# Reordering plain chunks and seven-product groups in the down projections of a two-block transformer kernel

## The chip, the cores and the metric

The kernel runs on one core of one Trainium2 chip. The metric is device time in microseconds (us). The profile is one execution of the program on that core; its times are counted from the start of the span.

## The reference, cut to what matters

Two transformer blocks work in turn on x, 256 tokens of width 2048 in fp32. Each block normalises, projects into several attention or recurrent branches, gates and mixes them, projects out, and then runs a feed-forward layer of inner width 5632:

```python
v = rms_norm(h, norm_ffn[l])
h = h + (jax.nn.silu(v @ w_ffn_gate[l]) * (v @ w_ffn_up[l])) @ w_ffn_down[l]
```

The second block has the same layer with its own weights. Only the last product of it, by `w_ffn_down`, is touched here.

## The kernel before, in words

**Matmuls.** Every fp32 value is split into a high part (ScalarE copies it into the reduced fp32 type, `w_hi`) and a low part (VectorE subtracts, `w_lo`). One product of a 128x128 tile with a 128x512 weight tile is three matmuls on TensorE (PE): high by high, high by low, low by high. They are all recorded at L768, ScalarE's weight splits at L1194, VectorE's two-operand operations at L1674.

**The stream of weights.** SyncE loads weights in chunks of four 128x512 tiles (1 MB) into `raw` slots (L604 to L616). There are three slots; inside the down projections two more are used, which carry the name `group_raw`. A load waits until VectorE has finished with the chunk that had the slot before. A chunk is split in two halves of two tiles. ScalarE and VectorE split three halves ahead of PE (`split_ahead`, L1175 and L1682), into four buffers.

**Blocks.** A block is 512 output columns. Its two token tiles are accumulated in one of two PSUM pairs (`acc`), by turns. Before PE writes a block's first product it waits until VectorE has emptied the block that had this accumulator before (`open_acc`, L836). After a block's last product VectorE adds both token tiles to the residual `resid` (L1743 on), and this frees the accumulator.

**Pairs and groups.** The feed-forward layer is cut in two parts, of six and five blocks of the inner width (24 and 20 tiles). The down projection of a part is four blocks of output columns, j = 0 to 3, worked as two pairs: an even block and an odd one. Some of the products of a pair are done as seven-product groups: instead of eight tile products for a 2x2x2 piece, seven, with sums of the operands that are made beforehand (`group_raw` to `scratch_made` in memory, long before). So a pair's order is a string: E is a plain chunk of the even block, O one of the odd block, S a group of the pair. A plain chunk of four tiles has 24 matmuls. A group has 21, but it needs four tiles from `scratch_made` and three from `w_sums`: two loads and four splits. In a part of 20 tiles with five groups each block has ten plain tiles, so its third E and third O are chunks of two tiles, with 12 matmuls.

**Groups' results.** Four of the seven products gather in the four PSUM banks `misc`. After the last group of a pair, the task `sums_out` (L1510, L2203) spreads them: ScalarE copies one bank to `sum_out`, and VectorE does eight operations of 128x512: two sums and three additions to the even and the odd block's residual first (u2, r11, u3, u4, r21), then three more (r12 and two on r22).

**Where a pair is cut.** `add_pair` (L150) writes the order out. Everything up to the last E or S belongs to the even block; what is behind it belongs to the odd one:

```python
cut = 1 + max(even.order.rindex("E"), even.order.rindex("S"))
for i, kind in enumerate(even.order):
    to = even if i < cut else odd
```

So the even block is emptied after the pair's last group, and only the chunks behind it run on PE meanwhile. In the kernel's very last block two more waits stand before it is emptied (L1753, and `lanes.finish` in `residual`, L327): all eight operations of `sums_out` come first.

```python
if b is plan.blocks[-1] and b.lead:
    e.wait_ge(s["sums_added"], SUM_OUT("r22", b.pair))
```

**Other orders.** Between the steps of the stream each engine does one step of its waiting tasks (`Lanes.step`, L192): the turning of the hidden layer for the next stage, `sums_out`, and others. The last two DMAs of each output block (L638, L640) follow the last additions.

Three parts use groups: the first of block one (f1, part 0), and both of block two (f2, parts 0 and 1).

Of the kernel before, what the change touches and what calls it, by code (L numbers as in the profile page):

```python
# [24 lines left out]
HALF_KT = 2  # L25
RAW_SLOTS, MORE_SLOTS, PART_SLOTS = 3, 2, 4
AHEAD = 3
ORDERS = {"f1": (("SEOESOSSSESO", "EOESSSSSESOO"), ()),
          "f2": (("SEOESOSSSESO", "EOESSSSSESOO"), ("SEOESSSESOO", "EOESSSSESOO"))}
EPS = 1e-6  # L30
LAM_INIT = 0.8 - 0.6 * math.exp(0.0)
MASKED = -1e30
# [14 lines left out]
def groups_of(mark, part):  # L47

    return ORDERS[mark][part][0].count("S") if ORDERS[mark][part] else 0


def stream_plan():
# [11 lines left out]
    def ffn(mark, gate, up, down, left):  # L64
        blocks, block = [], 0
        for part, n in enumerate(FF_PARTS):
# [3 lines left out]
            for j in range(NB):  # L70
                blocks.append(Block(f"{mark}down{part}{j}", down, j, 4 * block + 2 * pairs, 4 * n - 2 * pairs, BW,
                                    f"{mark}hidden{part}", lead=2 * pairs,
                                    sums=pairs if pairs and j % 2 == 0 else None,
                                    order=ORDERS[mark][part][j // 2] if pairs else ""))
            block += n
# [220 lines left out]
def walk(plan, lanes, stream, evacuate, part):  # L296
# [6 lines left out]
    def task(name, *args):  # L303
        lanes.task(name, part(name.split(":")[0], *args))
# [36 lines left out]
    def ffn(mark, left, gain):  # L341
        block = 0
        for half, n in enumerate(FF_PARTS):
            if ORDERS[mark][half]:
                task(f"group_sums:{mark}{half}", f"{mark}hidden{half}")
# [12 lines left out]
            downs = [f"{mark}down{half}{j}" for j in range(NB)]  # L358
            if ORDERS[mark][half]:
                lanes.finish(f"group_sums:{mark}{half}")  # L360
# [60 lines left out]
class Memory:  # L421


    def __init__(self, nc, ctx):
# [26 lines left out]
        self.raw_slot = [self.raw[:, i, :] for i in range(RAW_SLOTS)] + more  # L451
        pairs = max(groups_of(mark, part) for mark in ORDERS for part in range(len(FF_PARTS)))
        assert pairs <= 8
# [2142 lines left out]
```

How the kernel before makes its waits and increments, by code:

```python
def sync_program(e, m, s, plan, dram, out):  # L601
# [2 lines left out]
    def load_chunk(c):  # L604
        name, b, k, n, cols = plan.chunks[c]
        slot, _, before = plan.chunk_at[c]
        left = plan.chunk_of[c].left
        if plan.more_first.get(left) == c:
            for g in plan.part_groups[left][-2:]:
                e.wait_ge(s[f"group_stored{g % 2}"], 16 * (g // 2 + 1))
        if before is not None:
            e.wait_ge(s["w_lo_done"], plan.last_half[before])
        if name == "scratch_made":
            e.wait_ge(s[f"group_stored{b % 2}"], 16 * (b // 2 + 1))
        e.dma_start(m.raw_slot[slot][:, 0:n * cols], dram[name][b, :, k * cols:(k + n) * cols]).then_inc(
            s[f"raw_landed{slot}"], 16)
# [9 lines left out]
            s[done], 16)  # L626
    for j in range(2, NB):
        tiles = slice(CHUNK_KT * j, CHUNK_KT * (j + 1))
        e.dma_start(m.xT[:, tiles, :], dram["xT"][:, tiles, :]).then_inc(s[f"xT_landed{j}"], 16)
        load_chunk(j)
    for c in range(NB, len(plan.chunks)):
        load_chunk(c)
    for j in range(NB):
        b = plan[f"f2down1{j}"]
        if b.sums:
            e.wait_ge(s["sums_added"], SUM_OUT("r21", b.pair))
        e.wait_ge(s["token0_done"], j + 1)
        e.dma_start(columns_of(out[0], j), columns_of(m.resid[:, 0, :], j)).then_inc(s["tokens_stored"], 16)
        e.wait_ge(s[f"acc_freed{b.slot}"], b.after)
        e.dma_start(columns_of(out[1], j), columns_of(m.resid[:, 1, :], j)).then_inc(s["tokens_stored"], 16)
    e.wait_ge(s["tokens_stored"], 16 * 2 * NB)
```

## Time and profile before

| what | us |
|---|---|
| median of 3 runs (2855.62 to 2856.9) | 2855.72 |
| profiled execution | 2855.49 |
| its span | 2853.7 |
| PE busy | 2847.0 (100%) |
| DVE (VectorE) busy | 2236.5 (78%) |
| ACT (ScalarE) busy | 1426.8 (50%) |
| mean DMA rate over the span | 231 GB/s |

PE's clock is granted at 1.00 throughout. A matmul's record lasts longer than the time until the next one starts, so a busy PE says little; whether PE loses time is read from the starts of its matmuls and from its waits.

### The profile page before, as it was taken

To read this page: it belongs to the slowest core of one execution; us is meant where nothing else is said; L and a number is where in the kernel's file an instruction comes from. 1 tells how busy PE (TensorE), PEld (TensorE's weight loads), DVE (VectorE), ACT (ScalarE), POOL (GpSimd) and SP (SyncE) were. 2 spreads that over 40 slices of the span, in tenths; PEclk is the share of its full clock that TensorE was granted. 3 is DMA by queue.
4 is the path that set the end of the run, shared out by engine and by line. 5 is a ranking of instruction groups with operands and counts; after the bars stand their busy time and mean duration, and the time that the engine had idled before them with its cause. 6 is when DMAs were issued, how large, how long until landed. Compare 5 with 4: busy or idle time off the path is not lost.

```text
span 2853.7 us, 32230 instructions
## 1 busy us (share of the span) xinstructions
PE 2847.0 (100%) x12714; PEld 2351.6 (82%) x12714; DVE 2236.5 (78%) x3139; ACT 1426.8 (50%) x1833; POOL 66.5 (2%) x115
## 2 busy tenths in 40 slices
PE   9999999999999999999999999999999999999999
PEld 7888888888888888888888888888888888888887
DVE  6887777788879877767787866576898887778877
ACT  5554455444544456554456665444454444554455
POOL 1000000000000000010001000000000000000000
PEclk9999999999999999999999999999999999999999
DMA  7555555555588868675555545555557986778966
GB/s 289 185 194 200 188 194 186 185 202 197 187 307 316 318 248 295 230 248 187 203 188 201 179 169 192 174 189 180 196 192 252 338 320 247 282 264 301 332 256 244
DMA packets 99096, 660.29 MB, mean 231 GB/s; under 512 B 11726, under 2 KB 11746, under 8 KB 25729
## 3 DMA queue, kind: packets, MB, share of 16 engines
q1 hardware_dynamic: 82224, 569.45, 57.2%
q10 hardware_dynamic: 12528, 76.08, 7.0%
q0 software_dynamic: 4192, 12.70, 1.3%
q8 instruction: 100, 1.64, 0.2%
q14 instruction: 52, 0.42, 0.0%
HBM read 620.42 MB, written 39.34 MB: 231 GB/s over the span
## 4 chain that ended last, share of the span: by engine, by line
PE 98%; DVE 1%; ACT 0%; issue 0%; DMA 0%; DVEq 0%; ACTq 0%
PE acc L768 93%; PE misc L768 5%; DVE w_lo L1674 0%; PE misc L773 0%; DVE heads_turned L1788 0%; ACT w_hi L1194 0%; DVE resid L1674 0%; DMA xT<-in_x_first 0%; ACT junk L1172 0%; DVE sum_out L1674 0%; ACT stage L1167 0%; DVE decay L1677 0%; DVE akT L1788 0%; DVE stats L2364 0%; DVEq L2426 0%
## 5 line engine op out<-in xcount | busy, mean ns | idle before, releaser
L1194 ACT ACTIVATE w_hi<-raw 128x1024 fp32r<-128x1024 f32 (+1 forms) x1014 | 1057.6, 1048 | 1064.0 <-PE acc L768 1023.0
L1674 DVE TENSOR_TENSOR w_lo<-raw,w_hi 128x1024 fp32r<-128x1024 f32 (+2 forms) x1016 | 1221.2, 1208 | 462.2 <-ACT w_hi L1194 454.6
L768 PE MATMUL acc<-w_hi,u_hi 128*128 128x512 f32 (+1 forms) x1472 | 581.2, 395 | 1.4 <-DVE w_lo L1674 1.1
L768 PE MATMUL acc<-w_hi,u_lo 128*128 128x512 f32 (+1 forms) x1472 | 571.0, 388 | 0.0
L768 PE MATMUL acc<-w_lo,u_hi 128*128 128x512 f32 (+1 forms) x1472 | 570.3, 387 | 0.0
L768 PE MATMUL acc<-w_hi,v_hi 128*128 128x512 f32 x1408 | 547.9, 389 | 0.0
L768 PE MATMUL acc<-w_hi,v_lo 128*128 128x512 f32 x1408 | 547.8, 389 | 0.0
L768 PE MATMUL acc<-w_lo,v_hi 128*128 128x512 f32 x1408 | 547.7, 389 | 0.0
L768 PEld LDWEIGHTS acc<-w_hi,u_hi 128*128 128x128 f32 x1472 | 276.9, 188 | 61.0 <-DVE w_lo L1674 3.5
L768 PEld LDWEIGHTS acc<-w_hi,u_lo 128*128 128x128 f32 x1472 | 276.7, 188 | 57.7
L768 PEld LDWEIGHTS acc<-w_lo,u_hi 128*128 128x128 f32 x1472 | 277.1, 188 | 55.3
L768 PEld LDWEIGHTS acc<-w_hi,v_hi 128*128 128x128 f32 x1408 | 264.3, 188 | 55.9 <-issue 0.9
L768 PEld LDWEIGHTS acc<-w_hi,v_lo 128*128 128x128 f32 x1408 | 264.3, 188 | 55.0
L768 PEld LDWEIGHTS acc<-w_lo,v_hi 128*128 128x128 f32 x1408 | 264.3, 188 | 54.7
L1788 DVE STREAM_TRANSPOSE spare<-silu 32x256 f32<-32x256 f32 x352 | 153.4, 436 | 5.7
L1674 DVE TENSOR_TENSOR w_lo<-group_raw,w_hi 128x1024 fp32r<-128x1024 f32 x85 | 93.4, 1116 | 33.4 <-ACT w_hi L1194 32.4
L1194 ACT ACTIVATE w_hi<-group_raw 128x1024 fp32r<-128x1024 f32 x85 | 80.7, 971 | 61.3 <-PE acc L768 53.2
L768 PE MATMUL acc<-w_hi,f1hidden_hi 128*128 128x512 f32 x280 | 108.9, 389 | 0.0
L768 PE MATMUL acc<-w_lo,f1hidden_hi 128*128 128x512 f32 x280 | 108.9, 389 | 0.0
L768 PE MATMUL acc<-w_hi,f1hidden_lo 128*128 128x512 f32 x280 | 108.9, 389 | 0.0
L768 PE MATMUL acc<-w_hi,m_hi 128*128 128x512 f32 x256 | 99.7, 389 | 0.1
L768 PE MATMUL acc<-w_lo,m_hi 128*128 128x512 f32 x256 | 99.6, 389 | 0.0
(334 smaller groups left out, 2946.9 us busy)
## 6 DMA issues: line engine op xcount, KB each, us to landing
raw<-in_w_gates SPq DMA_DIRECT2D x112, 1024.0 KB, 4.8
raw<-in_w_ffn_gate SPq DMA_DIRECT2D x88, 1024.0 KB, 6.8
raw<-in_w_ffn_up SPq DMA_DIRECT2D x88, 1024.0 KB, 5.1
raw<-in_w_in SPq DMA_DIRECT2D x66, 1024.0 KB, 4.8
raw<-in_w_ffn_down SPq DMA_DIRECT2D x44, 1024.0 KB, 4.9
group_raw<-in_w_sums ACTq DMA_DIRECT2D x34, 1024.0 KB, 7.1
scratch_made<-group_raw ACTq DMA_DIRECT2D x34, 1024.0 KB, 8.1
raw<-in_w_out SPq DMA_DIRECT2D x32, 1024.0 KB, 4.8
```

What stands on the lines that cost most here:

```text
L768: return e.matmul(o, w, x, start=start, stop=stop, skip_group_check=True)
L1194: e.activation(m.w_hi[:, n % PART_SLOTS, 0:tiles * cols], m.raw_slot[slot][:, o * cols:(o + tiles) * cols], ACT.Copy).then_inc(s["w_hi_don ...
L1674: return e.tensor_tensor(o, a, b, op)
L1788: mm = e.transpose(to[32 * f:32 * f + 32, :, :, i, :], squares[32 * i:32 * i + 32, :, :, f, :])
```

## The change

Only the four strings of each order are changed. The number of E, O and S in each is the same.

```diff
-ORDERS = {"f1": (("SEOESOSSSESO", "EOESSSSSESOO"), ()),
-          "f2": (("SEOESOSSSESO", "EOESSSSSESOO"), ("SEOESSSESOO", "EOESSSSESOO"))}
+ORDERS = {"f1": (("EOSEOSSSESSO", "EOEEOSSSSSSO"), ()),
+          "f2": (("EOSEOSSSESSO", "EOEEOSSSSSSO"), ("SOEESSSOESO", "EOOESSSSESO"))}
```

In the second string of the parts with six groups (f1 and f2, part 0) all six groups now stand in a row, where five did. The first string of these parts ended in one chunk behind the last group before, and still does. The other three ended in two, and now end in one. For f2's part 1 this last chunk is the third O, of two tiles and 12 matmuls.

## Rows read from the trace of the kernel before

**Rows 1.** The page: busy time, share of the span, instructions; the chain's engines.

```profile
PE 2847.0 (100%) x12714; PEld 2351.6 (82%) x12714; DVE 2236.5 (78%) x3139; ACT 1426.8 (50%) x1833; POOL 66.5 (2%) x115
PE 98%; DVE 1%; ACT 0%; issue 0%; DMA 0%; DVEq 0%; ACTq 0%
```

**Rows 2.** Whole span, PE's waits: engine and line, releaser, us, times, longest.

```profile
PE acc L768 <- DVE w_lo L1674: 1.1, 2, 0.7
PE misc L768 <- POOL minus_half L664: 1.1, 1, 1.1
PE misc L768 <- ACT prob2T L1167: 0.4, 1, 0.4
PE acc L768 <- DVE u_lo L1680: 0.2, 1, 0.2
```

**Rows 3.** Engines by stretch (f1 part 0, f2 part 0, f2 part 1): length, busy (instructions).

```profile
1030.00:1152.40 122.40, 122.40 (x542) 101.35 (x541) 100.26 (x110) 71.59 (x75) 1.68 (x3) 1.00 0.77 277
2407.50:2530.00 122.50, 122.50 (x542) 101.43 (x541) 100.44 (x110) 71.58 (x75) 0.00 (x0) 1.00 0.75 269
2747.50:2849.80 102.30, 102.30 (x451) 84.20 (x450) 86.00 (x99) 56.90 (x60) 0.00 (x0) 1.00 0.68 244
```

**Rows 4.** Chain of waits, from f1's last group on: start, us, what.

```profile
1140.43 121.04 PE acc L768 x534
```

**Rows 5.** Timeline of PE around the kernel's last group: start, us.

```profile
2836.86 0.39 PE L768 MATMUL misc<-w_hi,f2hidden_hi 128*128 128x512 f32 x1
...
2841.62 0.39 PE L768 MATMUL acc<-w_hi,f2hidden_hi 128*128 128x512 f32 x1
...
2846.84 0.39 PE L768 MATMUL acc<-w_hi,f2hidden_lo 128*128 128x512 f32 x1
2847.06 0.39 PE L768 MATMUL acc<-w_hi,f2hidden_hi 128*128 128x512 f32 x1
...
2849.55 0.39 PE L768 MATMUL acc<-w_hi,f2hidden_lo 128*128 128x512 f32 x1
```

**Rows 6.** Timeline of DVE to the end.

```profile
2842.30 1.23 DVE L1674 TENSOR_TENSOR w_lo<-group_raw,w_hi 128x1024 fp32r<-128x1024 f32 x1 [0.19 <-ACT w_hi L1194]
2843.44 1.28 DVE L1674 TENSOR_TENSOR resid<-acc,resid 128x512 f32<-128x512 f32 x2
2844.64 0.68 DVE L1674 TENSOR_TENSOR sum_out<-misc,sum_out 128x512 f32<-128x512 f32 x1
...
2848.94 0.69 DVE L1674 TENSOR_TENSOR resid<-resid,misc 128x512 f32<-128x512 f32 x1
2849.74 1.29 DVE L1674 TENSOR_TENSOR resid<-acc,resid 128x512 f32<-128x512 f32 x2
```

**Rows 7.** Timeline of SP's queue: the last output DMA.

```profile
2851.05 0.33 SPq L640 DMA_DIRECT2D out_tokens<-resid  x1
```

**Rows 8.** Timeline around an emptied block of 1029.9: DVE starts after PE's last matmul.

```profile
1029.88 0.39 PE L768 MATMUL acc<-w_hi,v_lo 128*128 128x512 f32 x1
1030.38 0.75 DVE L1680 SCALAR_TENSOR_TENSOR silu<-silu,stats,acc 128x512 f32<-128x512 f32 x1 [0.42 <-PE acc L768]
```

**Rows 9.** Timeline of PE and DVE, end of f2 part 1's first pair.

```profile
2790.62 0.39 PE L768 MATMUL acc<-w_hi,f2hidden_hi 128*128 128x512 f32 x1
...
2791.30 1.23 DVE L1674 TENSOR_TENSOR w_lo<-group_raw,w_hi 128x1024 fp32r<-128x1024 f32 x1 [0.19 <-ACT w_hi L1194]
2792.44 1.28 DVE L1674 TENSOR_TENSOR resid<-acc,resid 128x512 f32<-128x512 f32 x2
2793.64 2.35 DVE L1674 TENSOR_TENSOR w_lo<-group_raw,w_hi 128x1024 fp32r<-128x1024 f32 x2
```

**Rows 10.** Timeline of DVE, the evacuation between f1's two pairs.

```profile
1087.68 1.28 DVE L1674 TENSOR_TENSOR resid<-acc,resid 128x512 f32<-128x512 f32 x2
```

**Rows 11.** Engines by stretch in f1's second pair; the last two columns are DMA share and GB/s.

```profile
1107.00:1114.70 7.70, 7.70 (x36) 6.38 (x35) 5.27 (x6) 5.03 (x6) 0.00 (x0) 1.00 0.63 228
1114.70:1131.00 16.30, 16.30 (x74) 13.49 (x73) 14.56 (x15) 12.55 (x14) 0.00 (x0) 1.00 0.98 361
```

**Rows 12.** The load behind five groups: SP's issue, the time to landing, ACT's first use.

```profile
1119.67 0.33 SPq L615 DMA_DIRECT2D group_raw<-in_w_ffn_down  x1
...
group_raw<-in_w_ffn_down SPq DMA_DIRECT2D x1, 1024.0 KB, 7.0
...
1128.28 1.06 ACT L1194 ACTIVATE w_hi<-group_raw 128x1024 fp32r<-128x1024 f32 x1 [0.46 <-PE misc L768]
```

## The prediction

> **What bounds the kernel now.** I read the page's busy times and chain first, then who PE waited for, then the starts of PE's matmuls in the three stretches that the change touches, and last VectorE's timeline at the end. TensorE is 98% of the chain that ends last and 100% busy [rows 1]. Busy is no proof, since a matmul's record lasts 0.39 us and the next one starts after 0.227 [rows 5]. The waits are: over the whole span PE waited for another engine five times, 2.8 us in all, and none of it can be in the down projections, because their releasers are the first loads, the warm-up and an attention task, or DVE's `w_lo` twice [rows 2]. The pitch of the matmuls confirms it. In the run of 534 matmuls behind f1's last group one takes 121.04 / 534 = 0.2267 us [rows 4]. f1's two pairs have 540 matmuls (12 groups of 21, 12 chunks of 24), which is 122.4 us, and the stretch between its first and last start is 122.4 us long; f2's part 0 is the same; part 1 has 450, 102.0 us, in a stretch of 102.2 [rows 3]. So the order before loses at most some 0.2 us of PE time in 347 us, and a new order of the same matmuls has nothing to gain there. What it can change is what stands behind PE: the tail of the kernel, and new waits.
>
> **The tail now.** The last group is followed by O (24 matmuls) and O (12). The group's first matmul starts at 2836.86, the first of the chunks at 2841.62, PE's last one of all at 2849.55 [rows 5]. VectorE first finishes a split, and begins to empty the even block at 2843.44, 1.82 us behind PE's step to the chunks. From there it works without a real gap: two operations for the even block, eight of `sums_out`, two for the odd block, the last ending at 2849.74 + 1.29 = 2851.03 [rows 6]. That is 7.59 us for 12 operations that come 0.60 apart. PE's last matmul ends at 2849.94, so VectorE ends 1.09 us behind it: two chunks, 8.16 us of PE, just about cover its work. The last DMA is issued 0.02 us after VectorE's end [rows 7], and the span ends 2.6 us later.
>
> **The tail after.** The order is now ...E S O with the last O of two tiles. PE's work is the same and ends at the same time if nothing stalls, but behind the last group's last matmul there are only 12 matmuls, 2.72 us. Counted back from the end, that last group matmul is the one at 2846.84, which ends at 2847.23 [rows 5]. VectorE can't have begun: the even block's last product and the banks of `sums_out` are this group's. No split is left to do either (all are issued three halves ahead), so it starts as soon as the semaphore comes. Where VectorE waits for PE in this way it starts 0.11 us after the matmul's end (1029.88 + 0.39 to 1030.38) [rows 8]; so at 2847.35. The same 12 operations in the same order follow, 7.59 us, and end at 2854.94 instead of 2851.03: +3.9 us. ScalarE's copy (under 0.6 us) is beside the first two. The two output DMAs hang on VectorE's last ones as before, so the whole shift reaches the end. The lower bound is 12 operations at 0.60 without the 0.3 us of small gaps, with an immediate start: 2847.23 + 7.3, +3.5; the upper one, if each of the six semaphore waits in the chain costs another 0.1 us where it was covered by other work, +4.5.
>
> **The boundary inside f2's part 1.** The first pair also ends in that chunk of 12 matmuls now, and the next pair opens with E, which needs the even accumulator. Before, PE steps behind the last group at 2790.62 and VectorE has emptied the even block at 2792.44 + 1.28 = 2793.72, 3.10 us later: it first has a split to do, of the half three ahead [rows 9]. That split is there after the change too. PE had 36 matmuls, 8.2 us, in between; it will have 2.72. It waits 0.4 us, and with the semaphore and a weight load that can't run ahead 0.5. Bounds: 0.2 (split earlier by its small idle time) and 1.2 (one more operation of 0.6 queued first). Nothing gives this back, since PE is the bound: +0.5.
>
> **The other boundaries.** Between the pairs of part 0 the cover is one chunk of 24, 5.44 us, before and after. Its evacuation ends at 1088.96 [rows 10]; the first pair's groups, three Es and two Os (246 matmuls) end 55.8 us after its start at 1030.1, at 1085.9. So here too it needs 3.1 us of 5.4, and PE does not wait. Behind the second pairs of part 0 the cover shrinks from 10.9 to 5.44 us in front of the next gate block. The same 3.1 us fit: 0, with 2.3 us to spare. The rest of `sums_out` slides into the gate block, which has eight halves to take it. The odd accumulator is asked for as long after its evacuation as before. **Openings.** E O first instead of S E asks for the last up block's accumulator later (5.4 us into the pair, where a group asks at 2.7), and for four tiles of the hidden layer that are long made; part 1 still opens with S. There was no wait in either, so it gives 0.
>
> **Six groups in a row.** A group takes 21 x 0.2267 = 4.76 us and needs 1.75 MB (1792 KB, 1.835 million bytes), that is 385 GB/s. Five groups in a row now drive the DMA engines to 0.98 busy and 361 GB/s over 16.3 us, where the first groups still live off loads made ahead [rows 11]. The load behind them is issued at 1119.67, lands 7.0 us later at 1126.7, and ScalarE takes it at 1128.28, for PE's sake and not the load's [rows 12]: 1.6 us of slack. PE comes to this chunk at 1131.4 (93 matmuls, 21.1 us, before the pairs' end at 1152.5), 3.1 us behind ScalarE, of which the two splits take 1.06 + 1.23; so a load could be some 2.4 us late before PE waits. The sixth group's first load now stands where that plain chunk did, of the same size and issue time. Its second is smaller than the load that stood there. The O behind lands when the same 2816 KB are through as before, and is used 2 us after the second: some 2 us of slack. The streaming slots, freed by use, keep the queue from growing. I take 0; below it can't go, and above, if the missing 24 GB/s had to be made up for one more group, 4.76 x 385/361 - 4.76 = 0.3 us for each, in two places.
> The Trainium skill has a rule against this change, in "DMA: Bandwidth & Descriptors", section "Bandwidth": loads from HBM are bound at some 358 GB/s for a core. The trace's 361 agrees [rows 11]. By that rule a group's loads alone are an estimated 5.1 us against its 4.76, which without slots in hand would be 0.4 us for each further group; with the slack above the sum stays.
>
> **Sum.** +3.9 (tail) +0.5 (boundary) +0 = +4.4 us. On the profiled execution, 2855.49, that is 2859.9. It stands 0.23 below the median of the runs, so for the median I say 2860.1.
>
> **Rivals.**
> 1. *The streak starves PE.* If the six groups become DMA-bound, each of the two streaks costs the used-up slack's overrun. For it: DMA share 0.98, slack down to 1.6 us. Against it: the row of five has the same load at the same place without a wait. It decides from where loads come 2.4 us late; at 0.3 us for the group and as much for each of the next two loads, 1 us per streak: +4.4 + 2 = 2862.1.
> 2. *Emptying takes the accumulators too late elsewhere.* If VectorE has two more operations (1.2 us) and ScalarE's splits shift with them, the 2.3 us of the part 0 boundaries shrink, and part 1's grows to 1.2. It decides where the evacuation ends over 5.4 us behind the group. Nothing in rows 9 and 10 is queued there. With 3.9 for the tail, 1.2 there and 0.4 behind each of the two second pairs of part 0 it is +5.9: 2861.6.
> 3. *Only the boundary or only the tail.* If VectorE's operations are faster when PE has ended (0.5 apart instead of 0.6), 7.6 us become 6.4: +3.2, 2858.9. This lies in the forecast's own range.
> 4. *The other side: not slower.* The opening. The first group of a pair starts while VectorE empties the up block, splits and turns the hidden layer; chunks first would relieve it. It decides only if the tail's chain were hidden, which needs 7.6 us behind the last group where 2.72 are left, and if PE did lose time at openings. It loses 0.2 us in all three stretches. Then -0.2: 2855.5. For it speaks only that the loss is there.
>
> **How the numbers follow.** Forecast 0.72, its own range 2858.7 to 2861.3; rival 1 0.11; rival 2 0.10; rival 4 0.03; the rest, 0.04, for something larger than all of them. 0.2% of the median, about what a measurement of this kernel can tell from no change, is 5.7 us: 2861.4. Of the forecast 0.68 lie below it and 0.04 above; of rivals 1 and 2 together 0.02 below and 0.19 above; rival 4 is all within; the rest is 0.01 faster and 0.03 slower. So within 0.2%: 0.68 + 0.02 + 0.03 = 0.73; slower by more: 0.04 + 0.19 + 0.03 = 0.26; faster by more: 0.01. Range for 8 in 10: 2857.8 to 2862.4.
>
> **What would show it.** The tail: between the last group's last matmul and the end of the last VectorE operation 7.6 to 7.8 us, with 12 matmuls beside it, and the span 3.9 us longer behind PE's last matmul (1.1 us becomes 5.0). The boundary: one idle time of PE of about 0.5 us near 2798, and a chain that goes through `resid` there. No idle time of PE in f1's part 0 and f2's part 0, where 540 matmuls still take 122.4 us. In the window of the six groups DMA share 0.98 and still "PE" as what ends ScalarE's waits; if a DMA ends them, rival 1 is at work. It is wrong if the span grows by less than 3 or more than 6 us.

## The result, and the profile after

| | before | after |
|---|---|---|
| median of 20 runs, us | 2855.84 | 2860.61 |
| lowest to highest | 2855.22 to 2857.26 | 2859.86 to 2862.21 |
| profiled execution | 2855.49 | 2862.21 |
| its span | 2853.7 | 2860.4 |
| PE's last matmul ends | 2849.94 | 2852.86 |
| VectorE's last operation ends | 2851.03 | 2857.78 |

The ratio is 1.0016, with a 95% interval of 1.0009 to 1.0023: 4.8 us slower, by the medians. The prediction was 2860.1, by +4.4. PE has the same 12714 matmuls in the same busy time as in [rows 1]; the page after:

```profile
PE 2847.7 (100%) x12714; PEld 2351.3 (82%) x12714; DVE 2235.5 (78%) x3139; ACT 1426.3 (50%) x1833; POOL 67.2 (2%) x115
```

**The tail.** First the timeline of PE after: the last matmul of the last group, and, 12 matmuls on, the last of all. Then the timeline of VectorE to the end, against [rows 6].

```profile
2849.75 0.39 PE L768 MATMUL acc<-w_hi,f2hidden_lo 128*128 128x512 f32 x1
...
2852.47 0.39 PE L768 MATMUL acc<-w_hi,f2hidden_lo 128*128 128x512 f32 x1
```

```profile
2847.93 1.23 DVE L1674 TENSOR_TENSOR w_lo<-group_raw,w_hi 128x1024 fp32r<-128x1024 f32 x1 [1.15 <-ACT w_hi L1194]
2850.18 1.29 DVE L1674 TENSOR_TENSOR resid<-acc,resid 128x512 f32<-128x512 f32 x2 [1.02 <-PE acc L768]
2851.38 0.68 DVE L1674 TENSOR_TENSOR sum_out<-misc,sum_out 128x512 f32<-128x512 f32 x1
...
2855.69 0.69 DVE L1674 TENSOR_TENSOR resid<-resid,misc 128x512 f32<-128x512 f32 x1
2856.49 1.29 DVE L1674 TENSOR_TENSOR resid<-acc,resid 128x512 f32<-128x512 f32 x2
```

VectorE now sits idle for 1.02 us before the even block and is released by PE; it had a split to finish there before. Then the same 12 operations take 7.60 us (7.59 before). They end 4.92 us behind PE's last matmul's end, where it was 1.09: +3.83 us.

**The boundary.** In PE's timeline one start is late. It is the first matmul of the next pair, behind the 12 of the last O; the bracket gives its idle time and what ended it. Below it, the chain of waits at this place.

```profile
2800.66 0.39 PE L768 MATMUL acc<-w_lo,f2hidden_hi 128*128 128x512 f32 x1
2800.88 0.39 PE L768 MATMUL acc<-w_hi,f2hidden_lo 128*128 128x512 f32 x1
2801.58 0.47 PE L768 MATMUL acc<-w_hi,f2hidden_hi 128*128 128x512 f32 x1 [0.30 <-DVE resid L1674]
```

```profile
2797.91 1.07 ACT w_hi L1194
2799.01 1.23 DVE w_lo L1674
2800.23 1.21 DVE resid L1674 x2
2801.44 0.14 issue
2801.58 22.04 PE acc L768 x96
```

From 2800.88 to 2801.58 is 0.70 us instead of 0.23: PE lost 0.47. The matmuls behind the pause are slow to follow too: over the whole place PE is 0.59 us later, here as in experiment 3. The chain shows why it waits: the split three halves ahead, the even block, and only then PE. Tail and boundary together are 4.42 us.

**The openings of the two parts of 24 tiles.** There is a third, small loss. In f1's part 0 the first weight load behind the first group waits for VectorE; the row is from the timeline of PEld (PE's weight loads) after:

```profile
1046.03 0.19 PEld L768 LDWEIGHTS acc<-w_hi,f1hidden_hi 128*128 128x128 f32 x1 [0.22 <-DVE w_lo L1674]
```

From the first matmul of f1's pairs to the first of the gate block behind them are 122.49 us, where it was 122.40. In f2's part 0 it is nearly the same, so the two add some 0.2 us. All four profiles whose parts of 24 tiles open with E O S (this one and those of experiments 1, 4 and 9) have this wait, and none of the others has it.

**What the profiled execution has besides.** It is the slowest of its 20 runs, 6.7 us above that of before, and 1.6 above the median of its own kernel. PE starts 0.3 us later into f1's pairs. And it waits for `w_lo` twice in the gate and up blocks of f2's part 0, which are written as before. The waits between 2080 and 2407, where the kernel before had none:

```profile
PEld acc L768 <- DVE w_lo L1674: 2.1, 2, 1.1
...
PE acc L768 <- DVE w_lo L1674: 1.2, 2, 0.7
```

In the starts of its matmuls these are 0.71 us at 2259.1 and 0.85 at 2303.6; with the slow matmuls behind each, PE is 1.9 us later by them. That is about what this execution has above the median. None of the experiments below with the changed orders has them in this size, and one whose program is untouched up to there has a smaller wait at the same place (0.3 us at 2258.5). I take them for scatter of that DMA-heavy stretch, which no run was made to prove.

### The profile page after: what moved, and what is told of

The parts are those of the page before. It is cut to its first block and busy times, and to the rows that moved or that the text cites. A ratio compares the mean times of both kernels' runs of the same rounds, so it can differ in the third digit from the quotient of the medians.

```text
span 2860.4 us, 32229 instructions
## 1 busy us (share of the span) xinstructions
PE 2847.7 (100%) x12714; PEld 2351.3 (82%) x12714; DVE 2235.5 (78%) x3139; ACT 1426.3 (50%) x1833; POOL 67.2 (2%) x115
## 5 line engine op out<-in xcount | busy, mean ns | idle before, releaser
L1674 DVE TENSOR_TENSOR w_lo<-group_raw,w_hi 128x1024 fp32r<-128x1024 f32 (+1 forms) x86 | 96.3, 1136 | 36.0 <-ACT w_hi L1194 34.6
L1194 ACT ACTIVATE w_hi<-group_raw 128x1024 fp32r<-128x1024 f32 (+1 forms) x86 | 83.6, 988 | 63.6 <-PE acc L768 51.9
L768 PE MATMUL acc<-w_hi,m_lo 128*128 128x512 f32 x256 | 99.6, 389 | 0.0
```

What stands on the lines that cost most here:

```text
L768: return e.matmul(o, w, x, start=start, stop=stop, skip_group_check=True)
L1194: e.activation(m.w_hi[:, n % PART_SLOTS, 0:tiles * cols], m.raw_slot[slot][:, o * cols:(o + tiles) * cols], ACT.Copy).then_inc(s["w_hi_don ...
L1674: return e.tensor_tensor(o, a, b, op)
```

## Experiments

Theory A is the prediction's: 3.9 us in the tail and 0.5 at the boundary inside f2's part 1. Theory B puts the time into the six groups in a row. The diffs show only what bears on the point. Each kernel ran beside the kernel before: medians 2855.81 for experiments 1 to 4, 2855.73 for 5, 6, 8 and 9, 2855.70 for 7. The intervals of the ratios are some 0.09% wide to each side, 2.5 us, so terms below that are read in the profiles.

**1. Only the two parts of 24 tiles.**

```diff
+ORDERS = {"f1": (("EOSEOSSSESSO", "EOEEOSSSSSSO"), ()),
+          "f2": (("EOSEOSSSESSO", "EOEEOSSSSSSO"), ("SEOESSSESOO", "EOESSSSESOO"))}
```

> The changed orders in the two parts of 24 tiles alone (f1 part 0 and f2 part 0, with six groups in a row); f2's part 1 as before. Theory A (the time stands in the tail, 3.9 us, and in the boundary inside f2's part 1, 0.5 us): no change, within 0.5 us of before, and no wait of PE in either pair stretch, though ScalarE's waits behind the six groups may end with a DMA. Theory B (the six groups in a row make loads late and PE pays in the blocks behind them): +0.5 to +2 us, with PE waits for w_lo in the first gate block behind the second pair.

2856.00, +0.2 us (ratio 1.0, 0.9991 to 1.0009). In f1's pairs no matmul is listed as waiting; only the weight load at the opening does, for 0.2 us, and again in f2's. The pairs take 122.49 us in both parts, 0.09 more than before, and PE's last matmul starts 0.21 later, as much as the median moved. ScalarE waited for loads behind f2's streak; the row is from the waits of this kernel between 2400 and 2545:

```profile
ACT w_hi L1194 <- DMA raw<-in_w_ffn_gate: 2.0, 2, 1.0
```

So the loads are late for ScalarE and not for PE. Theory B falls as a cause of the 4.8 us.

**2. Only the last pair.**

```diff
-("SEOESSSESOO", "EOESSSSESOO")
+("SEOESSSESOO", "EOOESSSSESO")
```

> Only the last pair of the kernel has its new order (EOOESSSSESO), so that 12 matmuls stand behind the last group instead of 36. Theory A: +3.9 us, VectorE ends 5.0 us behind PE's last matmul's end instead of 1.1. Theory B: 0, since no six groups stand in a row.

2859.84, +4.0 us (1.0013, 1.0004 to 1.0022). In its timelines PE's last matmul and VectorE's last two operations stand so:

```profile
2850.11 0.39 PE L768 MATMUL acc<-w_hi,f2hidden_lo 128*128 128x512 f32 x1
```

```profile
2854.13 1.29 DVE L1674 TENSOR_TENSOR resid<-acc,resid 128x512 f32<-128x512 f32 x2
```

2855.42 less 2850.50 is 4.92 us, as in the changed kernel.

**3. Only the first pair of f2's part 1.**

```diff
-("SEOESSSESOO", "EOESSSSESOO")
+("SOEESSSOESO", "EOESSSSESOO")
```

> Only the first pair of f2's part 1 has its new order (SOEESSSOESO). Theory A: one pause of PE of 0.5 us where the next pair's E waits for the even accumulator, and +0.5 us in all; the tail as before. Theory B: 0.

2856.47, +0.7 us (1.0002, 0.9993 to 1.0010, by itself no proof). The profile has the pause, and nothing else new; its chain of waits:

```profile
2796.08 1.07 ACT w_hi L1194
...
2797.18 1.23 DVE w_lo L1674
2798.40 1.21 DVE resid L1674 x2
2799.61 0.14 issue
2799.75 12.30 PE acc L768 x53
```

PE's pause is again 0.47 us, and PE is again 0.59 us later by it. The three parts done alone add up to 0.2 + 4.0 + 0.7 = 4.9 us, against 4.8 for all together.

**4. More cover behind the last group.** All the changed orders, but in f2's part 1 a block's two-tile chunk comes first, so the last O has four tiles.

```diff
-        k = CHUNK_KT * n
+        k, tiles = CHUNK_KT * n, min(CHUNK_KT, b.kn - CHUNK_KT * n)
+        if b.lead and b.kn % CHUNK_KT:
+            k, tiles = max(0, CHUNK_KT * n - HALF_KT), CHUNK_KT if n else HALF_KT
```

The next line of `add_chunk`, not shown, then takes `tiles` as the chunk's size.

> All the changed orders, but in f2's part 1 each block's two-tile chunk is its first and not its third, so that 24 matmuls (5.44 us) stand behind each pair's last group instead of 12; the work is the same. Theory A: the boundary needs 3.1 us and has 5.4, so its pause goes; in the tail VectorE can start 2.7 us earlier, so 3.9 becomes 1.2. In all +1.2 us against before, 3.2 less than the changed kernel. Theory B: as the changed kernel, +4.4 to +4.8, since the streaks of six are all there.

2858.54, +2.7 us (1.0008, 0.9999 to 1.0017) instead of +1.2. Both expected effects are there: the pause at the boundary is gone, and VectorE ends 2.39 us behind PE. But PE itself came 1.1 us later, by two pauses (0.25 and 0.78 us) at the opening of part 1. The chain of waits there:

```profile
2764.18 1.22 DVE w_lo L1676
2765.41 1.14 DVE f2hidden_lo L1676
2766.55 1.15 DVE w_lo L1676
2767.74 0.98 PE misc L770 x3
```

The short chunks had moved into the stretch where VectorE still turns and splits the last hidden block. There its timeline has up to four transposes (1.78 us) behind the split of a half (1.23 us), 3.06 us from split to split. PE takes 2.72 us for a half of a plain chunk, but 4.76 us for all four splits of a group. The edit left four halves of plain chunks instead of six between the part's first group and its next, so the last four transposes and the low part of the hidden block (`f2hidden_lo`) stand between the splits of that group. That this is the cause is read off the timelines; no run isolates it. The miss was mine, in the edit. So it was repeated without that side effect:

**5. The same in the last pair alone**, whose opening has no such work (the edit of 4 for its two blocks only, the order of 2).

```diff
+        if b.label in ("f2down12", "f2down13"):
+            k, tiles = max(0, CHUNK_KT * n - HALF_KT), CHUNK_KT if n else HALF_KT
```

> The last pair alone has its new order, with its blocks' two-tile chunks first and not third, so that 24 matmuls stand behind the last group; before 36, changed kernel 12. The opening of f2's part 1 is as before, so the 1.0 us that the fourth kernel lost there does not come. Theory A: +1.2 us in all, VectorE ends 2.4 us behind PE's last matmul's end. Theory C (the fourth kernel's +2.7 is the tail's, so cover buys less than its length): +2 us or more with PE's last matmul where it was.

2857.31, +1.6 us (1.0006, 0.9997 to 1.0015). PE's last matmul starts 0.17 us later than before, and VectorE ends 2.39 us behind its end. The rows are PE's first matmul behind the last group and its last of all, then VectorE's start on the even block and its end:

```profile
2844.51 0.39 PE L770 MATMUL acc<-w_hi,f2hidden_hi 128*128 128x512 f32 x1
...
2849.72 0.39 PE L770 MATMUL acc<-w_hi,f2hidden_lo 128*128 128x512 f32 x1
```

```profile
2844.91 1.28 DVE L1676 TENSOR_TENSOR resid<-acc,resid 128x512 f32<-128x512 f32 x2
...
2851.21 1.29 DVE L1676 TENSOR_TENSOR resid<-acc,resid 128x512 f32<-128x512 f32 x2
```

Theory C falls, by the profile: from 12 to 24 matmuls the end comes 2.53 us closer, of 2.72. The median alone, with an interval of -0.9 to +4.3 us, could not tell.

**6. Still more cover.**

```diff
-("SEOESSSESOO", "EOESSSSESOO")
+("SEOESSSESOO", "EEESSSSSOOO")
```

> Before, with the last pair's order EEESSSSSOOO: 60 matmuls (13.6 us) behind the last group. Theory A: all eight operations of the groups' results are hidden and VectorE ends 0.8 us behind PE's last matmul's end instead of 1.1: -0.3 us, too little for the clock of the runs, seen in the profile. Were cover worth its length without an end, it would be -5 us.

2855.38, -0.35 us (0.9999, 0.9990 to 1.0008). VectorE now waits for PE twice at the very end, and ends 0.72 us behind PE's last matmul (2850.26 + 0.39):

```profile
2846.48 0.69 DVE L1674 TENSOR_TENSOR resid<-resid,misc 128x512 f32<-128x512 f32 x1
2849.32 0.69 DVE L1674 TENSOR_TENSOR resid<-acc,resid 128x512 f32<-128x512 f32 x1 [2.16 <-PE acc L768]
2850.68 0.69 DVE L1674 TENSOR_TENSOR resid<-acc,resid 128x512 f32<-128x512 f32 x1 [0.67 <-PE acc L768]
```

Cover against VectorE's end behind PE: 12 matmuls 4.92 us, 24 2.39, 36 1.09, 60 0.72. From 24 to 36 only 1.3 of 2.7 us are gained, though VectorE's chain is not hidden yet. The reason is where it starts: 0.40 us behind PE's step to the chunks with 24 (2844.51 to 2844.91), 1.82 us with 36 [rows 5, rows 6], since it then has a split to finish first. Only with 60 is the chain hidden. This order is the best order tried, by less than the runs can tell.

**7. Six groups after fewer plain chunks.**

```diff
-("SEOESOSSSESO", "EOESSSSSESOO")
+("SEOESOSSSESO", "EOSSSSSSEEOO")
```

> Before, with EOSSSSSSEEOO as second pair of both parts of 24 tiles: six groups in a row that start after three plain chunks instead of six, so with fewer loads made ahead, but with four plain chunks behind. Theory A (five slots hold the queue; each group loses 0.3 us of slack): ScalarE's waits end with a DMA in the last two groups, PE waits 0 to 1 us in each streak, 0 to +2 us in all. Theory B (a streak of six is itself too long for the loads): +2 us and more.

2859.04, +3.3 us (1.0011, 1.0002 to 1.0021), more than theory A said. Yet no load is in it. PE pauses once in each part, at the first group, by 1.33 us. The waits between 1020 and 1160, then the chain:

```profile
PE misc L768 <- DVE resid L1674: 1.2, 1, 1.2
```

```profile
1102.14 0.61 DVE resid L1674
1102.75 0.02 issue
1102.77 0.70 DVE resid L1674
1103.47 0.14 issue
1103.61 1.63 PE misc L768 x6
```

The first group of a pair writes the four banks that `sums_out` of the pair before still reads. With three chunks between (16.3 us) the last of its operations comes at 1103.5, 17.5 us after PE's step behind the last group; four chunks (21.8 us) hide it, and the changed kernel has six. Twice 1.33 is 2.7 of the 3.3 us. Neither theory had this wait.

**8 and 9. Four streaming slots instead of five**, with the orders of before and with those of experiment 1.

```diff
-RAW_SLOTS, MORE_SLOTS, PART_SLOTS = 3, 2, 4
+RAW_SLOTS, MORE_SLOTS, PART_SLOTS = 3, 1, 4
```

> Before, with four streaming slots instead of five in the down projections. A load may then be issued one chunk later (2.4 us of PE in a streak of groups) against a slack of 1.6 us and 0.8 us of splits in hand: PE waits from the fourth or fifth group on, some 0.5 us a group. Theory A: +2 to +5 us over the three parts. If the slots are not what holds the slack: 0.

> The changed orders of the two parts of 24 tiles, with four streaming slots: against the run before it this shows what the sixth group in a row costs once the loads have no slack. Theory A: 0.5 us more for each of the two streaks, +0.5 to +1.5 us over the four-slot kernel with the orders of before. Theory B: +3 us or more over it.

2858.90 (+3.2 us; 1.0010, 1.0001 to 1.0020) and 2860.61 (+4.9; 1.0016, 1.0007 to 1.0025). With four slots DMAs end ScalarE's waits and PE feels it, in the first kernel (window 2740 to 2850):

```profile
ACT w_hi L1194 <- DMA group_raw<-scratch_made: 2.7, 2, 1.5
ACT w_hi L1194 <- DMA raw<-in_w_ffn_down: 2.1, 1, 2.1
PEld acc L768 <- DVE w_lo L1674: 1.6, 2, 0.8
```

and more so behind six groups in the second (1110 to 1160):

```profile
ACT w_hi L1194 <- DMA raw<-in_w_ffn_gate: 6.0, 3, 3.5
ACT w_hi L1194 <- DMA raw<-scratch_made: 2.8, 2, 2.0
...
PE acc L768 <- DVE resid L1674: 0.9, 1, 0.9
```

The two medians differ by 1.7 us, between theory A's 0.5 to 1.5 and theory B's 3 and more. The runs of each kernel scatter by 3 to 5 us and the two intervals overlap, so the medians alone don't show even the sign. The profiles point the same way: against the kernel before, the two parts of 24 tiles are 1.5 us longer in the first kernel and 3.8 in the second. But in part 1, where both have the same order and four slots, they lose 1.4 and 0.3 us, so one profile is uncertain by a microsecond. So the streak probably has a price with four slots; its size is open. With five slots experiment 1 shows none beyond the opening's 0.2 us.

The last row names the boundary behind the second pair: the gate block's first matmul waits until VectorE has emptied the even block, and VectorE came late to it because ScalarE's splits had waited for loads.

## Why the prediction was right, step by step

- *Nothing to gain.* Right: the kernel with the changed orders of part 0 alone was not faster, and PE's 540 matmuls in f1's pairs take 122.49 us instead of 122.40.
- *The tail, +3.9.* Right, in mechanism and size: 3.83 in the profile, +4.0 for the last pair alone. Its sub-steps hold too: no split was left to do; VectorE starts 0.04 us behind the group's end (2849.75 + 0.39 to 2850.18; forecast 0.11); the chain takes 7.60 us (forecast 7.59). Experiments 5 and 6 move the end by the cover alone, with the rest of the kernel as before.
- *The boundary, +0.5.* Right: a pause of 0.47 us, 0.59 with the slow matmuls behind it, at 2801 instead of near 2798, in the same form in experiment 3.
- *Openings, 0.* Off by 0.2 us: a weight load waits for VectorE's split in each of the two parts of 24 tiles, and PE loses 0.1 us each time.
- *Other boundaries, 0.* Right in time: PE waits at none of them. But the margin behind the second pairs was wrong. I said that emptying needs 3.1 us there, as elsewhere, which leaves 2.3. VectorE takes the even block up only after a split that ScalarE's wait for a gate load had made late:

```profile
1150.22 1.28 DVE L1674 TENSOR_TENSOR resid<-acc,resid 128x512 f32<-128x512 f32 x2
```

```profile
1152.93 0.39 PE L768 MATMUL acc<-w_hi,v_hi 128*128 128x512 f32 x1
```

  So it needs 4.0 us behind PE's step at 1147.49, and PE comes to the gate block 1.4 us after the end. In f2's part 0 it is the same. With four slots (experiment 9) this margin is gone and PE waits 0.9 us there. The late loads of rival 1 and the late emptying of rival 2 are one chain, and I had weighed them apart.

  I also looked only at the accumulators. That the first group of a pair waits for `sums_out` was in the code and stayed unpriced; experiment 7 shows what it costs with one chunk less.
- *Six in a row, 0.* Right in time, wrong in its margin. I said some 2 us of slack for the O behind. In the timeline of ScalarE after, that O is taken at 1144.35, some 0.9 us after it landed, and the next two loads end ScalarE's waits:

```profile
1144.35 1.06 ACT L1194 ACTIVATE w_hi<-group_raw 128x1024 fp32r<-128x1024 f32 x1 [0.46 <-PE misc L768]
...
1147.98 2.01 ACT L1194 ACTIVATE w_hi<-raw 128x1024 fp32r<-128x1024 f32 x2 [1.27 <-DMA raw<-in_w_ffn_gate]
1150.66 1.06 ACT L1194 ACTIVATE w_hi<-raw 128x1024 fp32r<-128x1024 f32 x1 [0.67 <-DMA raw<-in_w_ffn_gate]
```

  The sign that I had set for rival 1 appeared, but without its price: PE works three halves behind, and the waits were used up there. The other sign, a DMA share of 0.98 in the window of the six groups, did not: from 1125 to 1147 it is 0.95 at 333 GB/s. I had left out that the gate block goes back to three slots: its first load is issued only when a chunk of the streak is split (1140.49), and takes some 7.5 us.
- *Sum.* 4.4 forecast; 3.83 + 0.59 + 0.2 = 4.6 in the profile's tail, boundary and openings; 4.8 by the medians. The remaining 0.2 lies within what the runs tell.

The rule of the Trainium skill that I weighed ("DMA: Bandwidth & Descriptors", section "Bandwidth", some 358 GB/s for a core's loads from HBM) does not hold as a ceiling here, though the 361 GB/s that I set beside it [rows 11] fits it. In the same trace of before, loads alone move 381 GB/s over a window as long, in f2's part 1 (the last two columns are DMA share and GB/s):

```profile
2777.60:2793.90 16.30, 16.30 (x74) 13.49 (x73) 13.61 (x14) 10.85 (x13) 0.00 (x0) 1.00 1.00 381
```

So the 0.4 us for each further group that I had worked out from it has no support in the trace. What the loads can cost was seen only in experiments 8 and 9, where a slot less let their lateness through.

## What to carry to other kernels

When PE is the bound, count what must follow its last dependent product, and compare it with the matmuls that are left: here 12 operations of 0.60 us hung on the last group, and 12 matmuls (2.7 us) more behind it brought the end 2.5 us closer, the next 12 1.3, the next 24 0.4. Cover is worth nearly its length while the chain can start at once; it is worth less where other work of that engine comes first, and almost nothing once the chain is hidden. Ask the same at every inner hand-over of a buffer, where only the difference counts. And read margins, not waits alone: the loads' slack was gone behind the streak in the changed kernel while the time told nothing of it.

## What the runs showed that I had not expected

- Spreading the groups' results takes 17.5 us from PE's step behind the last group to the last addition, though its eight operations need 4.8: they are given out one step of the stream at a time. That sets how many plain chunks must stand between two pairs' groups (four).
- The DMA engines were 0.98 busy at 361 GB/s before, and one slot of 1 MB less is enough for PE to notice: 3.2 us for the orders of before. A sixth slot was not tried.
